# Feature-major tokens by DMA from a second layout, with the inverse norm folded behind the products

## The diff under test

Each tile is loaded in two layouts: token-major (`x`) as before, and feature-major (`xf`, prepared on the host, 4 KB a partition for a full tile). The feature-major tile is multiplied with norm_w on VectorE (`weigh`) and split straight into `xth` and `xtl`; there are no transposes of tokens. Neither layout is normalised. The inverse norm is applied behind the products: in the copy of the gk and ga product (`zs_copy`), in the mask that scales the decayed keys (`masked_rstd`, with norm_w on the turned sum, in the stage after), in the copies of the values and the statistics of the keys. The core's own 132 columns are still normalised in place (`xo`), by a row of inverse norms that TensorE spreads over the partitions (`spread_rstd`). The 20-row tile goes first in the order of the walk (`FLOW`), its token-major part is loaded a second time at the end, the suffix sums run two tiles behind instead of one, and the gk and ga products alternate between two banks. The low part of the token-major split moves from GpSimd to VectorE (`xn_lo`). The table products (`near_biases`) and their DMA chain move to the front of the program, and the small parameter loads are spread in the queue: tables first, the gate parameters behind the second tile, the rest later.

```diff
+FLOW = [NT - 1, *range(NT - 1)]
...
-    xraw = a1.take("xraw", [P, 3, D])
+    xraw = a1.take("xraw", [P, 2, D])
+    xf = a1.take("xf", [P, 2, D])
     xnh = a1.take("xnh", [P, 3, D], F32R)
     xnl = a1.take("xnl", [P, 3, D], F32R)
-    nwb = a1.take("nwb", [P, D])
...
+    def place(j):
+
+        return (j + 1) % NT
+
+    def visit(j):
+
+        return NT if j == NT - 1 else place(j)
...
+    LOGITS_LATE = (0, 1, 2, 3)
+    RB_IN = 4
...
+        def load_x(v):
+
+            j = FLOW[v % NT]
+            if v >= 2:
+                sp.wait_ge(rstd_done, v - 1)
+            if v >= 4:
+                sp.wait_ge(xn_done, v - 3)
+            sp.dma_start(xraw[0:rows(j), v % 2, :], x_d[cols(j), :]).then_inc(x_in[v % 2], 16)
+
+        def load_xf(g):
+
+            i = ORDER[FLOW[g]]
+            if g >= 2:
+                sp.wait_ge(xlo_done, g - 1)
+            sp.dma_start(xf[:, g % 2, 0:KT * ROWS[i]], xf_d[:, KT * COL[i]:KT * (COL[i] + ROWS[i])])\
+              .then_inc(xf_in[g % 2], 16)
...
+        sp.dma_start(c32[:], c32_d).then_inc(table_in, 16)
+        sp.dma_start(relb[:], relb_d).then_inc(table_in, 16)
+        sp.dma_start(nwt[:], nw_d).then_inc(nw_in, 16)
+        load_xf(0)
+        load_w(0)
+        load_xf(1)
+        sp.dma_start(c4, c4_d).then_inc(c4_in, 16)
         load_x(0)
         sp.dma_start(ident, cc_d[:, CC["ident"]]).then_inc(ident_in, 16)
-        sp.dma_start(nwb[:], nw_d.to_broadcast([P, D])).then_inc(nw_in, 16)
-        load_w(0)
         load_x(1)
+        sp.dma_start(wa2b[0:16, :], wa2_d).then_inc(gate_in, 16)
+        sp.dma_start(wa2b[16:17, :], ba_d).then_inc(gate_in, 16)
+        sp.dma_start(cx[:], cx_d).then_inc(gate_in, 16)
+        load_xf(2)
         sp.dma_start(cc[:, CC["ident"].stop:], cc_d[:, CC["ident"].stop:]).then_inc(const_in, 16)
         load_x(2)
-        sp.wait_ge(ready, 1)
-        sp.dma_start(wa2b[0:16, :], wa2_d).then_inc(small_in, 16)
-        sp.dma_start(wa2b[16:17, :], ba_d).then_inc(small_in, 16)
-        sp.dma_start(cx[:], cx_d).then_inc(small_in, 16)
+        load_xf(3)
+        load_x(3)
         sp.dma_start(pages[:], pages_d.to_broadcast([P, NPAGES])).then_inc(pages_in, 16)
-        for to, of in ((c32[:], c32_d), (c4, c4_d), (relb[:], relb_d),
-                       (kwb[:], kw_d.to_broadcast([P, P])), (lamv[:, 0, :], lq_d.to_broadcast([P, P])),
+        for to, of in ((kwb[:], kw_d.to_broadcast([P, P])), (lamv[:, 0, :], lq_d.to_broadcast([P, P])),
                        (lamv[:, 1, :], lk_d.to_broadcast([P, P])), (qw[:], qw_d.rearrange("a d -> d a")),
                        (kw[:], kw_d.rearrange("a d -> d a")), (dw[:], dw_d.rearrange("a d -> d a")),
                        (gw[:], gw_d.rearrange("a d -> d a")),
                        (ssmp[:], state_d.rearrange("(m r) d e -> (r d) m e", m=2))):
             sp.dma_start(to, of).then_inc(small_in, 16)
         load_w(1)
-        for j in range(3, NT):
-            load_x(j)
-        for w in range(2, 6):
-            load_w(w)
-        for w in range(6, FIRST["v"]):
-            load_w(w)
-
         sp.wait_ge(near_out, 1)
         sp.dma_start(band_d, band).then_inc(band_out, 16)
+        load_xf(4)
+        load_x(4)
         sp.wait_ge(band_out, 16)
         for h in range(H):
             sp.dma_start(skew_d[h:h + 1].rearrange("o (q x) -> o q x", q=P),
                          band_d[h:h + 1, :].unsqueeze(1).to_broadcast([1, P, 384])).then_inc(skew_out, 16)
+        load_xf(5)
+        load_x(5)
         sp.wait_ge(skew_out, 16 * H)
         for h in range(H):
             rel = skew_d[h, P - 1:P - 1 + P * 383].rearrange("(q x) -> q x", x=383)
             sp.dma_start(bias[:, h, 0:P], rel[:, P:2 * P]).then_inc(bias_in, 16)
             sp.dma_start(bias[:, h, P + TS:P + EXT], rel[:, P - NMETA:P]).then_inc(bias_in, 16)
             sp.dma_start(bias[:, h, P + EXT:NEAR], rel[:, 0:P]).then_inc(bias_in, 16)
-        sp.dma_start(far_mask[:], mrow_d[:, NEAR:TOK].to_broadcast([P, FAR])).then_inc(mask_in, 16)
+        load_xf(6)
+        load_x(6)
+        sp.dma_start(far_mask[:], mrow_d[:, NEAR:TOK].to_broadcast([P, FAR])).then_inc(bias_in, 16)
+        load_xf(7)
+        load_x(7)
+        load_xf(8)
+        load_x(8)
+        load_w(2)
+        load_x(9)
+        for w in range(3, FIRST["v"]):
+            load_w(w)
...
-            pool.wait_ge(hn_done, j + 1)
+            pool.wait_ge(x_in[visit(j) % 2], 16 * (visit(j) // 2 + 1))
             if n >= 3:
                 pool.wait_ge(u_done, n - 2)
             r = rows(j)
-            pool.tensor_copy(xnh[0:r, n % 3, :], xraw[0:r, j % 3, :]).then_inc(xn_hi, 1)
-            pool.wait_ge(xn_hi, n + 1)
-            pool.tensor_tensor(xnl[0:r, n % 3, :], xraw[0:r, j % 3, :], xnh[0:r, n % 3, :].bitcast(F32),
-                               ALU.subtract).then_inc(xn_done, 1)
...
-        def turn_x(j):
-
-            r = rows(j)
-            if j == 0:
-                pe.wait_ge(ident_in, 16)
-            for x in range(2):
-                if j == 0 and x == 0:
-                    pe.wait_ge(hn_half, 1)
-                else:
-                    pe.wait_ge(hn_done, j + 1)
-                if j >= 1:
-                    pe.wait_ge(xlo_done, 2 * (j - 1) + x + 1)
-                for k in range(HK):
-                    kk = HK * x + k
-                    ins = pe.transpose(bank[:, 4 + x, k * P:k * P + r], xraw[0:r, j % 3, kk * P:(kk + 1) * P],
-                                       ident[0:r, 0:r])
-                ins.then_inc(xt_done, 1)
...
+        def keys_gates(g):
+
+            j = FLOW[g]
             r = rows(j)
-            if j >= 1:
-                pe.wait_ge(zs_done, j)
-                if j - 1 not in LOGITS_LATE:
-                    pe.wait_ge(ga_out, j)
-
-            out, last = bank[0:r, 6, 0:W0N], KT - 1
+            if g >= 2:
+                pe.wait_ge(zs_done, g - 1)
+            out, last = bank[0:r, 4 + g % 2, 0:W0N], KT - 1
+            pe.wait_ge(xhi_done, g + 1)
             for x in range(2):
                 half_k = range(x * HK, (x + 1) * HK)
-                pe.wait_ge(xhi_done, 2 * j + x + 1)
-                if j == 0:
+                if g == 0:
                     pe.wait_ge(whi_done, x + 1)
                 for k in half_k:
                     pe.matmul(out, xth[:, k, cols(j)], weights(0, 0)[:, k, :], start=(k == 0), stop=False)
-                pe.wait_ge(xlo_done, 2 * j + x + 1)
+                pe.wait_ge(xlo_done, g + 1)
                 for k in half_k:
                     pe.matmul(out, xtl[:, k, cols(j)], weights(0, 0)[:, k, :], start=False, stop=False)
-                if j == 0:
+                if g == 0:
                     wait_lo(pe, x)
                 for k in half_k:
                     ins = pe.matmul(out, xth[:, k, cols(j)], weights(1, 0)[:, k, :], start=False, stop=(k == last))
-                if x == 0 and j - 1 in LOGITS_LATE:
-                    logits(j - 1)
+                if x == 0 and g - 1 in LOGITS_LATE:
+                    logits(g - 1, g - 2)
             ins.then_inc(zg_done, 1)
...
+        def spread_rstd():
+
+            pe.wait_ge(diag_r, 1)
+            pe.wait_ge(ga_out, RB_IN)
+            pe.matmul(bank[:, 6, 0:P], ones[:], xo_flat[:, 0:P], start=True, stop=True)
+            pe.matmul(bank[:, 6, P:OWNC], ones[0:EXT, :], xo_flat[0:EXT, P:OWNC], start=True, stop=True)\
+              .then_inc(rb_done, 1)
...
+        near_biases()
+        for g in range(NT):
+            keys_gates(g)
+            if g == RB_IN:
+                spread_rstd()
+            if g >= 2:
+                suffix(g - 2)
+            turn_ga(g)
+            if g - 3 >= 1:
+                add_u(g - 3)
+            if g not in LOGITS_LATE:
+                logits(g, g - 1)
+        add_u(NT - 3)
+        suffix(NT - 2)
...
-        def token_norm(j):
+        def token_norm(g):
+            j = FLOW[g]
             r = rows(j)
-            act.wait_ge(x_in[j % 3], 16 * (j // 3 + 1))
-            linked(act.activation(junk[0:r, :], xraw[0:r, j % 3, :], ACT.Square, accum_out=ssx[0:r, 0, j:j + 1]))
-            inverse_root(ssx[0:r, 2, j:j + 1], ssx[0:r, 1, j:j + 1], ssx[0:r, 0, j:j + 1], D).then_inc(rstd_done, 1)
-
-        def x_hi(j):
+            act.wait_ge(x_in[g % 2], 16 * (g // 2 + 1))
+            linked(act.activation(junk[0:r, :], xraw[0:r, g % 2, :], ACT.Square, accum_out=col_of(SUMSQ, j)))
+            inverse_root(col_of(RSTD, j), col_of(LOGM, j), col_of(SUMSQ, j), D).then_inc(rstd_done, 1)
+
+        def x_hi(g):
+            act.wait_ge(xw_done, g + 1)
+            act.activation(xth[:, :, cols(FLOW[g])], xf_of(g), ACT.Copy).then_inc(xhi_done, 1)
+
+        def zs_copy(g):
+            j = FLOW[g]
             r = rows(j)
-            for x in range(2):
-                act.wait_ge(xt_done, 2 * j + x + 1)
-                act.activation(xth[:, HK * x:HK * (x + 1), cols(j)],
```

(258 more changed lines are left out.)

155 lines of the change are left out of this document (63 added, 92 removed).

## The program it belongs to

```python
def rms_norm(x, w):
    xf = x.astype(jnp.float32)
    y = xf * lax.rsqrt(jnp.mean(xf * xf, axis=-1, keepdims=True) + RMS_EPS)
    return y * w.astype(jnp.float32)

def mixer_inputs(h, norm_w, w_in, q_norm_w, k_norm_w, gla_wa2, gla_ba):
    hn = rms_norm(h, norm_w).astype(h.dtype)
    z = hn @ w_in
    dq, dk, dv, dg, gq, gk, gv, gg, ga = jnp.split(z, idx, axis=-1)
    dq = rms_norm(dq.reshape(B, T, DIFF_HEADS, 2, DIFF_DK), q_norm_w)
    dk = rms_norm(dk.reshape(B, T, DIFF_HEADS, 2, DIFF_DK), k_norm_w).astype(h.dtype)
    lg = jax.nn.log_sigmoid((ga @ gla_wa2 + gla_ba).astype(jnp.float32)) / GLA_GATE_NORM

def gla_chunk(S, q, k, v, lg):
    b = jnp.cumsum(lg, axis=1)
    ...
    S_new = jnp.exp(b_last)[..., None] * S + jnp.einsum('bshd,bshe->bhde', k * jnp.exp(b_last[:, None] - b), v)
```

## Where the time went without the edit

| what | value |
| --- | --- |
| median of 3 runs | 356.54 us (355.55 to 360.0) |
| the profiled execution, slowest core | 358.02 us |
| its span, core 3 (all cores) | 356.0 us (342.2 to 356.0) |
| PE, PEld busy | 93%, 80% |
| DVE, ACT, POOL busy | 52%, 43%, 30% |
| mean granted TensorE clock, core 3 | 0.971 |
| HBM read, written | 43.63 MB, 2.20 MB |
| the chain that ended last | PE 72%, DVE 9%, DMA 6%, ACT 5%, issue 4%, SPq 4% |
| first stage (86 to 96 us is its end) | VectorE 8.5 to 8.6 us busy of each 10 us from 46 to 76 us |

### Its profile

The page is one execution under the profiler, slowest core; times in us unless marked ns, Lnnn a source line. Parts: engine busy times, 40 slices in busy tenths (PEclk is TensorE's granted clock), DMA queues, the critical chain, the costliest instruction groups (busy, mean ns, idle before and its releaser), DMA issues.

```text
span 356.0 us, 6728 instructions; the slowest of 8 cores (342.2 to 356.0 us)
## 1 busy us (share of the span) xinstructions
PE 329.4 (93%) x2681; PEld 284.8 (80%) x2681; DVE 183.9 (52%) x386; ACT 152.7 (43%) x335; POOL 105.1 (30%) x88
## 2 busy tenths in 40 slices
PE   0779998899999999998969999999999999999996
PEld 0759877786679988987759987978877788899996
DVE  1734788972443877654514664125354544453364
ACT  3546865543444566553323422222453244264430
POOL 0072144443054776454630045266300000000000
PEclk9988999999998999999989999699999999999999
DMA  7871122400156799978992026065600000622101
GB/s 176 265 244 66 60 62 85 147 14 0 61 156 197 211 279 299 321 160 230 205 329 113 0 93 180 25 186 173 253 1 6 0 2 0 208 72 107 63 0 63
DMA packets 17526, 45.48 MB, mean 128 GB/s; under 512 B 3663, under 2 KB 7056, under 8 KB 17496
## 3 DMA queue, kind: packets, MB, share of 16 engines
q1 hardware_dynamic: 12376, 28.27, 27.0%
q0 software_dynamic: 5120, 16.78, 15.2%
HBM read 43.63 MB, written 2.20 MB: 129 GB/s over the span
## 4 chain that ended last, share of the span: by engine, by line
PE 72%; DVE 9%; DMA 6%; ACT 5%; issue 4%; SPq 4%; POOL 1%; DVEq 0%
PE bank L697 10%; PE bank L699 10%; PE bank L698 9%; PE bank L703 8%; PE bank L704 7%; DMA page<-kpool,idx 3%; PE bank L1112 3%; DMA ssmp<-state 2%; PE bank L887 2%; PE bank L1072 2%; PE bank L721 2%; PE bank L1013 2%; ACT e L1392 2%; PE bank L758 2%; PE bank L724 1%
## 5 line engine op out<-in xcount | busy, mean ns | idle before, releaser
L697 PE MATMUL bank<-wh,xt_s 128*128 128x256 f32 (+1 forms) x288 | 86.1, 299 | 0.0
L699 PE MATMUL bank<-wl,xt_s 128*128 128x256 f32 (+1 forms) x288 | 82.6, 287 | 0.0
L698 PE MATMUL bank<-wh,xt_s 128*128 128x256 f32 (+1 forms) x288 | 82.4, 286 | 0.0
L697 PEld LDWEIGHTS bank<-wh,xt_s 128*128 128x128 f32 (+1 forms) x288 | 53.2, 185 | 5.3 <-issue 4.3
L698 PEld LDWEIGHTS bank<-wh,xt_s 128*128 128x128 f32 (+1 forms) x288 | 53.3, 185 | 0.5
L699 PEld LDWEIGHTS bank<-wl,xt_s 128*128 128x128 f32 (+1 forms) x288 | 53.1, 184 | 0.5
L649 POOL DMA_INDIRECT page<-vpool,idx x32 | 32.1, 1004 | 49.2 <-PE bank L1013 38.8
L649 POOL DMA_INDIRECT page<-kpool,idx x32 | 35.7, 1115 | 35.7 <-PE bank L699 15.2
L1468 DVE TENSOR_TENSOR wl<-raw,wh 128x1024 fp32r<-128x1024 f32 (+1 forms) x27 | 33.0, 1225 | 12.2 <-ACT wh L1186 8.4
L703 PE MATMUL bank<-xt_s,wh 128*128 128x264 f32 x144 | 38.9, 304 | 0.0
L704 PE MATMUL bank<-xt_s,wl 128*128 128x264 f32 x144 | 37.2, 292 | 0.0
(11 more groups left out here) (299 smaller groups left out, 660.2 us busy)
## 6 DMA issues: line engine op xcount, KB each, us to landing
raw<-w SPq DMA_DIRECT2D x34, 512.0 KB
xraw<-x SPq DMA_DIRECT2D x8, 512.0 KB, 5.7
raw<-w SPq DMA_DIRECT2D x2, 544.0 KB
skew_d<-band_d SPq DMA_DIRECT2D x4, 192.0 KB
xres<-xt SPq DMA_DIRECT2D x1, 528.0 KB, 3.6
yt<-ys SPq DMA_DIRECT2D x4, 132.0 KB
nwb<-norm_w SPq DMA_DIRECT2D x1, 512.0 KB, 7.4
page<-kpool,idx POOLq DMA_INDIRECT x32
```

The lines of the kernel that those rows point to most:

```text
L697: pe.matmul(out, ah, bh, start=start, stop=False)
L698: pe.matmul(out, al, bh, start=False, stop=False)
L699: return pe.matmul(out, ah, bl, start=False, stop=stop)
```

## Timing with the edit

Change in run time: +10.9%.

The kernel after the change took 395.89 us (median of 4 runs, 394.64 to 397.43), before 358.27 us (median of 4 runs): a ratio of 1.109, 95% interval 1.1035 to 1.1151. The forecast was 341.5 us with a range of 334 to 349 us.

What follows compares the result with a forecast made beforehand. The first stage was taken as bound partly by TensorE, partly by the loop of small steps between engines. Gains of 3 + 2 + 8 + 3 = 16 us, less 1 us for scaled copies, gave 341.5 us, range 334 to 349.

Steps and rivals of the forecast that it cites:

- The stage: First stage, ending near 96 us: the change acts there, bound partly by TensorE and partly by small steps between engines.
- its share of the end: Behind the first stage TensorE is busy nearly all the time, so what the stage gives back should reach the end.
- The start: Start of the first stage: first product at 7 to 8 us instead of 12.5 us, counted as 3 us gained.
- 2 us for the gate parameters: First gate product: its 2.1 us wait for the whole batch of small loads goes, counted as 2 us.
- The transposes: First stage, TensorE: eight transposes take 0.88 us; over nine full tiles 8 us of work is gone.
- VectorE's balance: First-stage tiles: VectorE's added low split, some 1.3 us a tile, about cancels against faster 256-column steps without GpSimd's subtraction.
- the pace: First-stage tile loop, 10.0 us a tile, about 2 us over its products' need: 3 us of stalls gone in all.
- The way to the other side: First stage: VectorE's added work and twelve queued bias loads set 11 us a tile, giving 364 us; slower overall had 0.03.

## Looking back

### Why the prediction was wrong

The main cause. The change cost 37.6 us (358.3 to 395.9 us), and about 28 us of it are one wait that comes back in every round of the tiles: the load of the next token-major tile starts only when VectorE has made the low split of an earlier one (its low fp32r part, the last step that reads the slot), and that split stood near the end of VectorE's round. With that one instruction moved to the front of the round and nothing else changed, the kernel took 368.1 us. With a third slot in the ring instead it took 366.5 us, and with both 364.9 us. With the split on GpSimd, outside VectorE's order, it took 366.7 us (one execution). In the kernel after the change ScalarE waited 28.9 us in all for these loads; with either of the first two repairs some 2.5 us. The 28 us hold the low clock that came and went with this wait.

Point by point:

- The stage was right, and so was its share of the end. The forecast put the whole effect into the first stage and said that it would reach the end. The stage ended 44.7 us later and the span was 39.6 us longer.
- The start (3 us, and 2 us for the gate parameters) had the right sign and less than half the size: the first product came at 10.1 us and not at 12.5 us, later than the 7 to 8 us that were forecast, as it waited for the high part of the weights. The first gate product, without the wait of 2.1 us for the small loads, came 1.5 us earlier.
- The transposes (8 us of TensorE's work) did go, but they were not where the time was any more. This term assumed that TensorE bounds the stage. That had been near the truth before, with 8.7 to 10 us of TensorE busy in each 10 us. It was false after, with 3 to 8 us.
- VectorE's balance was right. The low split came to it at 1.22 us a tile. The two steps of 256 columns that had run beside GpSimd's subtraction fell from 1.01 and 1.09 us on average to 0.47 and 0.49 us, for seven tiles 8.5 us added and 7.9 us taken away.
- The step that failed is the pace: the forecast counted "3 us of stalls gone, no more". In its place the rounds got longer: the first four between the loads of token-major tiles took 18.1, 17.1, 17.5 and 14.0 us, 26.7 us more than four of the old 10.0 us. The forecast weighed the amount of work on each engine and took no account of the loop. Three lines of the diff closed it: the ring went from three slots to two, the condition for a load became the end of VectorE's low split, and the squares of the next tile went ahead of the copy of the finished product in ScalarE's order. A round became VectorE's part (8 to 11 us from the gate copy to the split), the load (3.8 to 5.2 us from issue to use) and the squares, the copy and the turn of the gate rows (2.6 us): 14 to 18 us where it had been 10.0 us. The first two of these lines were each undone alone. That the squares put behind the copy would do the same was not run.
- The way to the other side that was named, VectorE's added work and the in-order queue with twelve bias loads at 11 us a round, had the direction and neither the cause nor the size. With the tables' DMA chain alone back at its old place the kernel took 391.2 us, so the queue was worth 4.7 us while the slots were short. With three slots and the early release, clearing the queue gave nothing (368.9 us, against 364.9 us without). VectorE counts only when the loop is open: with the decay ahead of the high split as well, one of its rounds was full for 10 us.

What the low clock did. In the kernel after the change the granted clock was 0.66 to 0.70 on average from 40 to 90 us, so TensorE was at the lower of its two levels (1.2 and 2.4 GHz) for more than half of that time. Groups of four products that ran one after the other took 1.27 us (the first) and 1.11 us (the next) in such stretches, and 0.77 and 0.66 us at full clock. TensorE's busy time in each 10 us times the missing share of the clock sums to about 15 us between 30 and 120 us. This is an estimate that spreads the busy time evenly, and how much of it reached the end of the stage is not shown. TensorE had been idle for much of 30 to 40 us (2.9 us busy of 10) before the clock fell. With the early release alone TensorE was busy for 9.7 us and not 4.7 us from 60 to 70 us, and the clock was 1.00 where it had been 0.66. So much of the low clock followed from the waits and went with them. The Trainium skill, "TensorE: Matmul & The Clock Gate", Part 1, says of this gate that "activity releases the throttle"; these two windows agree. From 40 to 60 us the clock stayed at 0.67 to 0.71 even with three slots, the early release and a cleared queue, though TensorE was busy for 7.6 and 9.1 us of the two 10 us; just before, from 36 to 40 us, it had been busy for 1.5 us of 4. With three slots alone, and with the decay first, the clock was 0.68 to 0.70 from 40 to 50 us and 1.00 from 50 to 60 us. No run separates what this costs.

What stays open. The best kernel tried had three slots, the early release, the decay ahead of the high split on ScalarE and the decayed keys first on VectorE. It took 360.3 us, 3.3 us more than the kernel before beside it (ratio 1.009, 1.0044 to 1.0135), though the transposes are gone. Its stage ended at 109.5 us and not at 99.7 us. One further wait was shown, that for the decay behind the weighing and the high split: with the new order the stage was 5.7 us shorter than with three slots and the early release alone. What holds the rest was not tested. The trace of this kernel offers three candidates: the DMA queue with the band's store, its skew and the bias loads, through which its chain runs from 24 to 55 us, VectorE's full round from 62.1 to 72.2 us, and the low clock from 40 to 50 us.

### What to carry to other kernels

When a change moves the instruction that frees a buffer, write down the loop: release, load, first use, and all that stands in front of that use on its in-order engine. Its length against the present round decides, and it is not seen in any engine's busy time. A ring that gets shallower and a release that moves into a busier engine's order can do their harm only together: here undoing either one alone gave back 28 to 29 of the 38 us.

Look at what a moved operation stands behind as well as at what it costs. The squares of the next tile cost 1.06 us, but they held the copy of the finished product until the next tile had landed.

### What the runs showed of the hardware

A VectorE operation with two SBUF operands that begins beside GpSimd's fp32 subtraction of 1024 columns does its work, in these traces, only when that subtraction has ended. With the split on GpSimd, a VectorE product of one column a partition that began beside such a subtraction took 2.34 us and ended with it (0.14 to 0.16 us in the kernel with three slots, the early release and the decay first), and an addition of 1056 columns took 3.46 us, where the next operation of that size took 1.26 us. In the kernel before, a step of 256 columns took 2.63 us where it took 0.48 us in rounds without the overlap. The Trainium skill, "GPSIMD Engine Reference", section "1. Specifications", names this contention for VectorE instructions "with two SBUF inputs"; these traces agree. So moving the subtraction from GpSimd to VectorE cost VectorE almost nothing here: 8.5 us of work added in seven tiles, 7.9 us less in two of its neighbours.
